# Order of clamps, half-product sums and the decode prefix on VectorE in a hybrid mixer layer

## The diff under test

In VectorE's slots the two clamps are put ahead of the two sums of half products (slots 14, 20 and 26, that is u = 6, 12 and 18), and at slot 14 the decode prefix is put behind both. Ahead of all stand, as before, the scan and the subtraction of unit u - 1. No instruction is added, removed or altered; the other engines' programs stay as they are.

```diff
                     if u >= 1:
                         log_weights(g, u - 1, first)
-                    if t == 14:
-                        decode_log_weights(0)
...
                     if not first and t in (4, 6):
                         product_sum(g, first, t // 6, 3)
                         product_sum(g, first, t // 6, 7)
+                    if u >= 0 and u % 2 == 0:
+                        clamp(g, u, first)
+                        clamp(g, u + 1, first)
                     if u > 0 and u % 6 == 0:
                         product_sum(g, first, 1 + u // 6, 3)
                         product_sum(g, first, 1 + u // 6, 7)
-                    if u >= 0 and u % 2 == 0:
-                        clamp(g, u, first)
-                        clamp(g, u + 1, first)
+                    if t == 14:
+                        decode_log_weights(0)
                     if t > 0:
                         for p in pairs_at(t - 1):
                             reduce_pair(g, p)
```

## The computation

```python
def _stick_breaking(q, k, v, b_sb, q_pos, k_pos):
    z = einsum('bqhd,bkhd->bhqk', q, k) * (HEAD_DIM ** -0.5) + b_sb
    mask = k_pos[None, :] < q_pos[:, None]
    log_keep = where(mask, log_sigmoid(-z), 0.0)
    after = cumsum(log_keep, axis=3, reverse=True) - log_keep
    a = where(mask, exp(log_sigmoid(z) + after), 0.0)
    return einsum('bhqk,bkhd->bqhd', a, v)

def _mixer_layer(x, c, conv_prev, attend, ...):
    shift, scale, gate = split(silu(c) @ w_ada + b_ada, 3)
    h = _rmsnorm(x, g_pre) * (1 + scale) + shift
    hc, bc, cc, gc, q, k, v, ga = split(h @ w_in, ...)
    u = cc * hc
    conv_y = sum(conv_w[i] * u_pad[:, i:i + L] for i in range(3))
    ya = _rmsnorm(bc * conv_y, g_conv) * silu(gc)
    o = attend(q, k, v, b_sb)
    yb = _rmsnorm(o, g_attn) * silu(ga)
    m = concatenate([ya, yb]) @ w_out
    y = x + gate * _rmsnorm(m, g_post)
    return y, k, v, new_conv
```

## Baseline

| | before |
|---|---|
| median of 3 runs | 843.14 us |
| profiled execution, its own time | 843.7 us |
| its span in the profile | 842.0 us |
| TensorE (PE) busy | 793.6 us, 94% |
| VectorE (DVE) busy | 540.7 us, 64% |
| ScalarE (ACT) busy | 349.1 us, 41% |
| GpSimd (POOL) busy | 429.5 us, 51% |
| mean granted TensorE clock | 0.987 of full speed |

### Profiler output for the unedited kernel

The page is one execution under the profiler, slowest core; times in us unless marked ns, Lnnn a source line. Parts: engine busy times, 40 slices in busy tenths (PEclk is TensorE's granted clock), DMA queues, the critical chain, the costliest instruction groups (busy, mean ns, idle before and its releaser), DMA issues. The chain is left out here.

```text
span 842.0 us, 14505 instructions
## 1 busy us (share of the span) xinstructions
PE 793.6 (94%) x4445; PEld 521.4 (62%) x4445; DVE 540.7 (64%) x739; ACT 349.1 (41%) x722; POOL 429.5 (51%) x230
## 2 busy tenths in 40 slices
PE   0899999999999999999999999999999999999995
PEld 0455776666787676668866766787566664443442
DVE  2576679786585888838759786585788844223334
ACT  6310155775122667811255685122557821121122
POOL 0104896574787577566965475787566620100000
PEclk9989999999999999999999999999999999999998
DMA  8999767577689888776898776879877787564001
GB/s 325 325 328 302 226 224 221 183 233 228 227 257 311 260 257 263 241 240 217 292 290 263 251 236 203 271 234 311 275 222 250 227 281 316 144 207 139 38 26 52
DMA packets 131072, 197.85 MB, mean 235 GB/s; under 512 B 10026, under 2 KB 51031, under 8 KB 130995
## 3 DMA queue, kind: packets, MB, share of 16 engines
q1 hardware_dynamic: 99794, 181.20, 65.6%
q10 hardware_dynamic: 31200, 15.73, 6.6%
HBM read 185.25 MB, written 11.66 MB: 234 GB/s over the span
## 5 line engine op out<-in xcount | busy, mean ns | idle before, releaser
L622 POOL TENSOR_TENSOR prod<-ring,qb 128x1024 f32<-128x1024 f32 x128 | 308.7, 2427 | 199.8 <-DMA ring<-in_cache_k_dram 90.6
L1347 PE MATMUL ps<-hT,wsl 128*128 128x258 f32 (+1 forms) x640 | 174.7, 419 | 0.0
L1201 DVE TENSOR_REDUCE zd<-prod 128x16 f32<-128x1024 f32 x128 | 154.3, 1213 | 26.5 <-POOL prod L622 26.1
L1347 PEld LDWEIGHTS ps<-hT,wsl 128*128 128x128 f32 x640 | 119.3, 191 | 54.1 <-issue 19.8
L1347 PE MATMUL ps<-xT,wS 128*128 128x258 f32 x352 | 92.1, 385 | 0.0
L1347 PE MATMUL ps<-xT,wsl 128*128 128x258 f32 x352 | 89.5, 386 | 1.4 <-DVE gab L1082 0.9
L1211 DVE TENSOR_SCALAR zc<-ps,bsb 128x512 f32<-128x512 f32 (+3 forms) x96 | 54.8, 612 | 46.4 <-PE ps L1347 46.4
L1347 PE MATMUL ps<-ring,apad 128*8 128x512 f32 (+1 forms) x608 | 82.4, 623 | 1.8 <-DMA ring<-in_cache_v_dram 1.5
L662 ACT ACTIVATE rise<-ps,bsh 128x512 f32<-128x512 f32 (+3 forms) x96 | 55.3, 576 | 50.2 <-DVE zc L1211 50.1
L1347 PEld LDWEIGHTS ps<-xT,wsl 128*128 128x128 f32 x352 | 62.9, 190 | 21.3 <-issue 6.0
L1225 DVE TENSOR_TENSOR_SCAN ps<-rise,ps 128x512 f32<-128x512 f32 (+3 forms) x64 | 65.5, 1024 | 13.2 <-ACT ps L662 13.1
(11 more groups left out here) (239 smaller groups left out, 1021.7 us busy)
## 6 DMA issues: line engine op xcount, KB each, us to landing
ring<-in_cache_k_dram SPq DMA_DIRECT2D x256, 256.0 KB, 3.6
ring<-in_cache_v_dram SPq DMA_DIRECT2D x256, 256.0 KB, 3.2
wsl<-in_w_in_dram ACTq DMA_DIRECT2D x30, 512.0 KB, 6.8
ring<-in_w_ada_dram SPq DMA_DIRECT2D x6, 2048.0 KB, 11.0
xT<-in_x_prompt_dram SPq DMA_DIRECT2D x2, 2048.0 KB, 10.0
out_dram<-oT SPq DMA_DIRECT2D x8, 512.0 KB, 4.4
ring<-in_x_prompt_dram SPq DMA_DIRECT2D x8, 512.0 KB, 8.6
xT<-y_parts SPq DMA_DIRECT2D x6, 512.0 KB, 10.3
```

Source lines behind the costliest of these rows:

```text
L622: pool.tensor_tensor(prod[:, p % 2].rearrange("p (j c) -> p j c", j=2), kring[:, p % 4], qb[:, p // 16].unsqueeze(1).to_broadcast([P, 2, H ...
L1201: v.tensor_reduce(zd[:, t // 16, :, r:r + 2], prod[:, t % 2].rearrange("p (j h d) -> p h j d", j=2, h=NH), AX_X, ALU.add)\
L1347: return nc.tensor.matmul(out, l, r, start=start, stop=stop, skip_group_check=True)
```

## A guess before measuring

TensorE, busy 94% of the span, was taken to bound the kernel. Slot 26's 3.6 us plus slot 20's 0.8 less slot 14's 0.8 gave 3.6 us more: 846.7 us, between 842.5 and 850.

## Timing with the edit

Slower: a run takes 0.8% more time than it did.

| | before | after |
|---|---|---|
| median | 841.94 us (13 runs) | 848.87 us (13 runs) |
| ratio | 1 | 1.008, 95% interval 1.0061 to 1.0098 |
| profiled execution, its own time | 843.7 us | 849.05 us |
| its span | 842.0 us | 847.3 us |
| TensorE busy | 793.6 us | 792.8 us |

The account below looks back on a forecast made before the run.

Parts of the forecast that it names:

- within 0.5%: Whole kernel: the time stays within 0.5% of before, chance 0.55; slower by over 0.5% had 0.37, faster 0.08.
- the term for slot 14: Units 6 and 7: product loses nothing, and exponentials over 1.5 us sooner shorten TensorE's wait: 4 x 0.2 = 0.8 us gained.
- Slot 26: Units 18 and 19: sums end near 336.4 instead of 335.36, so TensorE stands about 0.9 us: 4 x 0.9 = 3.6 us.
- Slot 20: Units 12 and 13: second sum ends near 313.0, TensorE comes at 312.83: 0.2 us, four times, 0.8 us lost.
- nothing lost: Units 6 and 7: sums behind the clamps end near 288.5, before TensorE starts its products at 288.64.
- The earlier clamps: Units 6 and 7: exponentials start over 1.5 us sooner, scan no longer idles 0.19 us, TensorE's 0.51 us wait shrinks by about that.
- The decode prefix: Units 6 and 7: moved behind clamps and sums, it ends near 290.0, ahead of its user, which comes after 290.8.
- The way to the other side: Earlier clamps remove most of TensorE's 8.3 us log-weight waits and unit 18's products are reached later: about 839 us.
- The other condition: Unit 18: TensorE reaches the products later than in the trace before; part of the way to about 839 us.

## Looking back

### Why the prediction was right, but for one slot

**Outcome.** The prediction said 846.7 us, between 842.5 and 850, with "within 0.5%" as the likeliest case. The kernel took 848.87 us, 0.8% more (0.61 to 0.98%). The direction of the time and the mechanism at two of the three slots were right, and the range held the time; the likeliest class was wrong, because the term for slot 14 was off in size and in sign. The figure itself came out nearer than the sum behind it: the forecast was 3.6 us more, and 6.9 us were measured (5.1 to 8.3). It started from 843.14 us, the median of three runs, where the median of 13 is 841.94 us; those 1.2 us are luck.

**Main cause.** The sums of half products stand behind the two clamps in VectorE's order, and TensorE's next product needs them. The clamps take their own 1.1 to 1.3 us first, and VectorE's wait for the scores, which the sums used to fill at slot 20 and the sums and the decode prefix at slot 14, now stands ahead of the sums too. TensorE's waits for these sums rose from 0.9 us to 6.8 us in the profiles, 5.9 us more, with the busy time of every engine within 0.8 us of what it was. With the sums behind the clamps at slots 14 and 26 alone (and the decode prefix last at slot 14), the kernel took 848.41 us against 841.69, as slow as with the whole change on the same chip (848.06 us).

**Slot 26, right.** The prediction added up VectorE's instructions after the end of its chain and had TensorE stand 0.9 us in each of four groups, 3.6 us. The trace shows waits of 0.88 us, and the stretch around the slot is 0.95 us longer in every group, 3.8 us. With this slot alone reordered the kernel took 844.48 us against 841.73, 2.8 us more (1.5 to 4.2).

**Slot 20, right.** The prediction was 0.8 us. The trace shows 0.21 us in each group, 0.8 us. Alone it can't be measured: 841.59 us against 841.73.

**Slot 14, wrong.** This is the step that failed: the prediction named the end of the scores, 286.92 us in the trace before, and yet had the clamps done near 287.8 us, which fits a start near 286.42 us, when VectorE's chain ends. It found "nothing lost" for the product, took VectorE's total in the slot as unchanged, and counted 0.8 us gained from an earlier scan. In fact both clamps wait for the end of all four score matmuls. From there a sum needs 1.33 us for the clamps and 0.75 us for the two sums, so it ends near 289.0 us. TensorE started the product at 288.64 us in the trace before, and even that was not its own time, as the prediction took it: the second sum had ended at 288.59 us. With only the decode prefix moved back, where the sum is done early, TensorE takes this product 2.64 us after the scores, which is 288.43 us here.

The changed kernel shows it: scores end at 288.72, clamps start at 288.75, the second sum ends at 290.82, the product starts at 290.88 after a wait of 0.58 us. In the first group, where TensorE has no page matmuls in this slot, the wait is 1.57 us, against 0.92 before. The product comes later by 0.44 us, in the first group by 0.65. Slot 14 costs 0.56 us in the first group and 0.32 us in the second, near 1.5 us in all, where the forecast was 0.8 us gained. That is 2.3 us of the 2.6 us by which the forecast of the trace's sum (3.6 us) missed what the slots add up to (6.2 us).

**The earlier clamps, wrong at slot 14.** ScalarE began the functions of unit 6 about 1.5 us sooner after the scores (1.94 us in place of 3.49), and VectorE's scan of unit 6 no longer idled 0.19 us, as forecast. But VectorE now stood idle 0.53 us for the scores, and still had the sums, the prefix and a reduction to do ahead of that scan. So the scan started later, 5.78 us after the start of the scores in place of 5.43, and the log weights of unit 6 reached TensorE later, 7.78 us in place of 7.44 (7.22 in the first group). This 0.34 us, and 0.56 us in the first group, is what the slot costs. TensorE's wait at unit 6 fell from 0.51 to 0.42 us only because TensorE itself came later, held at the product; nothing was gained. Which of the two delays sets the cost shows in the kernel with only the decode prefix moved: there the first group's wait for the sum is gone, the wait at unit 6 grows to 0.98 us, and the stretch from unit 4 to unit 6 is just 0.10 us shorter than before.

**The decode prefix, right.** It was forecast to cost nothing when moved behind the clamps. With it alone moved, the kernel took 840.49 us against 841.73 (ratio 0.9966 to 0.9999). Of this gain the trace of the first group shows 0.1 us and the four groups together none at this slot, so it is not explained. In the changed kernel the prefix ended at 292.33 us and the product that overwrites its bank started at 293.05 us without a wait.

**The way to the other side.** The strongest way to a faster kernel was that earlier clamps take away most of the 8.3 us for which TensorE waits for log weights. In this profile the waits fell by 2.2 us, to 6.1, but no gain of the clamps shows in them. In slot 14 they fell by 0.09 us a group while the log weights came later. Most of the rest is the wait for unit 4, which stands ahead of the moved instructions in its group: 0.82, 0.73 and 1.00 us in groups 2 to 4 before, none after, and 0.27, 0.75 and 2.14 us in the kernel with slots 14 and 26 reordered, which was 6.7 us slower. So that wait does not go with the kernel's time; whether the change has a part in it is open. The other condition, that TensorE would reach the product of slot 26 later, did not come about: it was held there for 0.88 us.

### What to carry to other kernels

Where one engine serves both a long chain (clamp, exponential, scan) and a short answer for the bottleneck engine (a sum that the next matmul needs), put the answer first, as the kernel before did here. An earlier start of the chain's head gained nothing here, because the same engine had to do the rest of the slot's work before the chain's next step. When an instruction is moved ahead of another, write down all that it waits for, not only its own engine: everything behind it in the order inherits that wait, as the sums here inherited the wait for both heads' scores. Check too what filled that wait before: work that is taken out of it is added to the engine's chain. Other work, like the prefix here, could go behind both at no cost, as its reader came later still.

### What the runs showed of the hardware that was not expected

The scores of two units, on 64 rows of the array each, end together for the reader. In the first group of the changed kernel the rows by shape, 129.9 to 131.2 us, show all four weight loads by 130.1 us (the columns are count, shortest, median and longest ns, first and last start):

```profile
L1347 PEld LDWEIGHTS ps<-kT,qT x4: 183/184/186, 130.0 to 130.1; 64*128 64x128 f32 x4
L1347 PE MATMUL ps<-kT,qT x4: 589/641/693, 130.0 to 130.5; 64*128 64x512 f32 x4
```

Four matmuls of 589 to 693 ns take 1.13 us in all, so they overlap in part, and the first clamp starts at 131.12 us, 0.03 us after the last of them. In the profiles before and after, wherever VectorE idles for scores ahead of a pair of clamps, the first clamp starts 0.02 to 0.04 us after the end of the four matmuls. The Trainium skill, page "TensorEngine Tiling (Array Packing)", section "Tiling Modes", lists two independent tiles of 64 x 128 in two-fold row tiling; the overlap agrees with that. In those cases no first unit of a pair was clamped half a pair earlier.

The parts of the kernel that the change leaves alone vary from run to run. The first wait of TensorE for log weights ends at 120.36 us before, 121.43 us after and 122.19 us in the second profile of the changed kernel, with 0.56, 1.29 and 0.90 us waited. The transposes for unit 4 of the first group, ahead of anything that was changed, start 1.08 us later after than before. The stretch behind unit 22 of the last group, which no edit touches either, varies more: 168.35 us before, 169.13 us after, and between 165.1 and 171.3 us in the eight profiles of this case. In the longest of them, that of the kernel with slot 14 alone reordered, the granted TensorE clock was 0.70 from 713.34 to 723.34 us and 0.83 from 733.34 to 743.34 us; whether that makes the whole difference was not tested. A comparison of one profile's span with another's (842.0 and 847.3 us) therefore has some us in it that are not the change's.
